# First block's feed-forward: normed rows ahead of the first product, against raw rows with the root joined behind it

**Profile.** One profiled execution on the slowest core, in us unless ns is written; L12 is line 12 of the kernel. 1 busy time (PEld: TensorE's weight loads), 2 busy tenths in 40 slices (PEclk: granted clock), 3 DMA queues, 4 the chain that ended last, 5 costly groups with the idle time before them and its releaser, 6 DMA issues. The chain is left out here.

```text
span 3600.8 us, 46138 instructions
## 1 busy us (share of the span) xinstructions
PE 3417.6 (95%) x17790; PEld 2834.9 (79%) x17790; DVE 1881.0 (52%) x2313; ACT 1354.1 (38%) x1993; POOL 537.2 (15%) x376
## 2 busy tenths in 40 slices
PE   7999989999998998999998999899999999999998
PEld 5776877888777687788876888788888788868887
DVE  5364347777536434777755652533333656655444
ACT  4366234444336623434433443312212344333232
POOL 0031003433103200433311110100000100000000
PEclk9999999999999999999999999999999999999999
DMA  3201323443220123344310001111111011112221
GB/s 132 82 1 60 104 105 140 159 159 114 89 85 1 59 94 117 129 153 151 138 53 18 19 13 71 47 60 69 58 60 69 24 67 52 58 36 90 97 93 70
DMA packets 59473, 287.73 MB, mean 80 GB/s; under 512 B 10816, under 2 KB 12096, under 8 KB 32064
## 3 DMA queue, kind: packets, MB, share of 16 engines
q1 hardware_dynamic: 59328, 285.77, 22.6%
HBM read 283.64 MB, written 2.10 MB: 79 GB/s over the span
## 5 line engine op out<-in xcount | busy, mean ns | idle before, releaser
L162 PE MATMUL ps<-h_hi,w_hi_rest 128*128 128x512 f32 (+1 forms) x1072 | 385.1, 359 | 4.5 <-DVE h_lo L396 4.5
L163 PE MATMUL ps<-h_lo,w_hi_rest 128*128 128x512 f32 (+1 forms) x1072 | 363.3, 354 | 0.0
L1371 POOL TENSOR_TENSOR ada_context<-ada_context,ada_scaled 128x768 f32<-128x768 f32 x112 | 288.3, 2574 | 439.2 <-ACT ada_scaled L1483 434.2
L165 PE MATMUL ps<-h_hi,w_lo_rest 128*128 128x512 f32 (+1 forms) x1072 | 321.9, 355 | 0.0
L151 DVE TENSOR_TENSOR w_lo_mix<-w_raw,w_hi_mix 128x2048 fp32r<-128x2048 f32 x92 | 210.7, 2290 | 190.3 <-ACT w_hi_mix L145 190.3
L162 PE MATMUL ps<-h_hi,w_hi_mix 128*128 128x512 f32 x736 | 290.0, 394 | 14.7 <-DVE h_lo L1544 12.4
L435 POOL TENSOR_TENSOR x<-x,y 128x512 f32<-128x512 f32 (+1 forms) x32 | 62.3, 1947 | 1531.8 <-DVE y L443 1531.8
L163 PE MATMUL ps<-h_lo,w_hi_mix 128*128 128x512 f32 x736 | 288.6, 392 | 0.0
L165 PE MATMUL ps<-h_hi,w_lo_mix 128*128 128x512 f32 x736 | 288.3, 392 | 0.0
L145 ACT ACTIVATE w_hi_rest<-w_raw 128x2048 fp32r<-128x2048 f32 x81 | 154.5, 1909 | 326.7 <-PE ps L165 315.4
L1603 DVE TENSOR_TENSOR y<-ps,y 128x512 f32<-128x512 f32 (+1 forms) x224 | 165.9, 751 | 211.6 <-PE ps L165 211.1
(11 more groups left out here) (405 smaller groups left out, 7502.2 us busy)
## 6 DMA issues: line engine op xcount, KB each, us to landing
w_raw<-in_stream SPq DMA_DIRECT2D x205, 1024.0 KB, 4.9
ada_raw<-in_ada_w SPq DMA_DIRECT2D x128, 384.0 KB, 5.1
cmp_w<-in_cmp_w SPq DMA_DIRECT2D x8, 1024.0 KB, 4.9
mla_raw<-in_stream SPq DMA_DIRECT2D x8, 512.0 KB, 3.6
x<-in_x SPq DMA_DIRECT2D x1, 2048.0 KB, 8.9
out<-x SPq DMA_DIRECT2D x8, 256.0 KB, 2.0
x<-in_ctx SPq DMA_DIRECT2D x1, 1024.0 KB, 11.2
consts<-in_consts SPq DMA_DIRECT2D x1, 768.0 KB, 11.7
```

The source lines that it names most:

```text
L162: pe.matmul(out, whi, xhi, start=start, stop=False)
L163: pe.matmul(out, whi, xlo, start=False, stop=False)
L165: last = pe.matmul(out, wlo, xhi, start=False, stop=stop)
L1371: pool.tensor_tensor(ada.context, ada.context, ada.scaled[:, j % 2, :], ALU.add).then_inc(m["context"], 1)
```

**Old kernel.**

| what | value |
|---|---|
| time, median of 3 executions | 3599.83 us (3599.14 to 3599.87) |
| the profiled execution's own time | 3602.62 us |
| span in its trace | 3600.8 us |
| mean granted TensorE clock | 0.98 |
| PE busy | 3417.6 us (95%) |
| DVE busy | 1881.0 us (52%) |
| ACT busy | 1354.1 us (38%) |
| POOL busy | 537.2 us (15%) |
| hidden tiles leave PSUM on DVE (L1581) | 64 times, median 691 ns, first at 549.1 us |
| the root's rows go to SBUF on ACT (L1473) | twice, at 548.5 and 1455.7 us |

**Task.**

```python
def rms_norm(x, g):
    xf = x.astype(jnp.float32)
    y = xf * lax.rsqrt(jnp.mean(xf * xf, axis=-1, keepdims=True) + RMS_EPS)
    return (y * g.astype(jnp.float32)).astype(x.dtype)

# hybrid_layer, first block: D_MODEL = 1024, D_FF = 4096, SEQ = 512
    ...
    x = x + rms_norm(<attention output> @ w_out, norm_g[1])
    h = rms_norm(x, norm_g[2])
    x = x + rms_norm(jnp.square(jax.nn.relu(h @ w_ff1)) @ w_ff2, norm_g[3])

# second block: the same kind of feed-forward, with shift and scale on h
def sqrelu_mlp(h, w1, w2):
    return jnp.square(jax.nn.relu(h @ w1)) @ w2
```

**Change tried.** The first block's feed-forward takes the path of the second block. The mean square of `x` is summed on TensorE tile by tile, its root is spread, the rows are scaled and split behind it, and the first product waits for these rows. ScalarE takes the hidden tiles out of PSUM with a relu, and VectorE squares them. The second weight unit of the feed-forward is split on VectorE between the residual and the root, where before its high half was made on ScalarE at the end of the projection and its low half on VectorE around the first root. The matmuls of the two products and the loop over the groups stay as they are.

```diff
--- before.py
+++ after.py
@@ -434,15 +434,13 @@
         e.wait_ge(self.scaled, len(self.parts) * (t + 1))
         e.tensor_tensor(self.x[:, t, 0:n.tok], self.x[:, t, 0:n.tok], n.src[:, t, 0:n.tok], ALU.add).then_inc(sem, 1)
 
-    def dve(self, dve, behind=None):
+    def dve(self, dve):
         n = self.norm
-        for t in range(n.kt + 2 if behind else n.kt):
-            if behind and t >= 2:
-                behind(t - 2)
-            for c0, w, scale in self.parts if t < n.kt else ():
+        for t in range(n.kt):
+            for c0, w, scale in self.parts:
                 dve.scalar_tensor_tensor(n.src[:, t, c0:c0 + w], n.src[:, t, c0:c0 + w], scale[:, t:t + 1],
                                          n.rb[:, c0:c0 + w], ALU.mult, ALU.mult).then_inc(self.scaled, 1)
-            if t % 2 and t < n.kt:
+            if t % 2:
                 self.add(dve, t - 1, self.even)
 
     def pool(self, pool):
@@ -1253,7 +1251,7 @@
     return n0 + UNITS_MERGE
 
 
-def stage_project(nc, k, name, stream, n0, xhi, xlo, y, tok, last_unit, y_norm, split=0, pause=8, beyond=False):
+def stage_project(nc, k, name, stream, n0, xhi, xlo, y, tok, last_unit, y_norm, split=0, pause=8):
 
 
 
@@ -1298,15 +1296,13 @@
                 act.activation(y[:, j, 0:tok], k.ps[:, base:base + tok], ACT.Copy).then_inc(taken, 1)
                 act.wait_ge(taken, j + 1)
                 y_norm.act_square_behind(act, j)
-                if j % 2 and j // 2 + 2 < 5 + beyond:
+                if j % 2 and j // 2 + 2 < 5:
                     split_hi(act, k, n0 + j // 2 + 2, (ready, j + 1))
     return n0 + 4
 
 
 def stage_mlp(nc, k, name, stream, n0, y, hid_hi, hid_lo, tok, post, pre, last_unit, y_norm, post_norm=None,
-              ada=None, root_rows=None):
-
-
+              ada=None):
 
 
 
@@ -1333,10 +1329,6 @@
     T1, T2 = 4, KT
     last_u = n0 + UNITS_FF
     squares = (k.acc, k.diag)
-    behind = root_rows is not None
-    if behind:
-        gains = pre[0][2]
-        raw_hi, raw_lo, rows_done = k.sem(f"{name}_raw_hi"), k.sem(f"{name}_raw_lo"), k.sem(f"{name}_root_rows")
 
     with nc.Block() as block:
         @block.sync
@@ -1376,21 +1368,9 @@
                 n_post.pe_all(pe)
             else:
                 n_post.pe_spread_columns(pe)
-            if behind:
-                unit_ready(pe, k, n0)
-                keep_busy(pe, k, 6, 6)
-                outs = [tile_out(k, j, tok)[1] for j in range(2)]
-                w = [unit_tiles(k, n0, 0, KT, 256, j) for j in range(2)]
-                for i in range(KT):
-                    pe.wait_ge(raw_lo, i + 1)
-                    for j in range(2):
-                        last = mm3(pe, outs[j], *w[j][i], [(k.hhi[:, i, 0:tok], k.hlo[:, i, 0:tok])], i == 0, i == KT - 1)
-                        if i == KT - 1:
-                            last.then_inc(s["ready"], 1)
-            else:
-                n_pre.pe_all(pe, 9)
-                unit_ready(pe, k, n0)
-                first_tiles(pe, k, n0, 256, 2, tok, lambda i: normed.pe_wait(pe, i), s["ready"])
+            n_pre.pe_all(pe, 9)
+            unit_ready(pe, k, n0)
+            first_tiles(pe, k, n0, 256, 2, tok, lambda i: normed.pe_wait(pe, i), s["ready"])
 
             def sum_rows(it, quarter):
                 if quarter == 0:
@@ -1419,14 +1399,7 @@
                     else:
                         pe.wait_ge(s["added"], T2 * it + j - 2 * T1 + 1)
                     _, outs = tile_out(k, j % ring, tok)
-                    if first and behind and j == 2:
-                        w = unit_tiles(k, n, 0, KT, 256, 0)
-                        dense_tile(pe, k, outs, w, k.hhi, k.hlo, tok, None, range(0, 3))
-                        n_pre.pe_column_sums(pe)
-                        dense_tile(pe, k, outs, w, k.hhi, k.hlo, tok, None, range(3, 5))
-                        n_pre.pe_rows(pe)
-                        last = dense_tile(pe, k, outs, w, k.hhi, k.hlo, tok, None, range(5, KT))
-                    elif j < T1:
+                    if j < T1:
                         last = dense_tile(pe, k, outs, unit_tiles(k, n, 0, KT, 256, j % 2), k.hhi, k.hlo, tok)
                     elif j == T1:
                         dense_tile(pe, k, outs, unit_tiles(k, n, 0, 4, 512, 0), hid_hi, hid_lo, tok,
@@ -1463,17 +1436,8 @@
                 n_post.act_all(act)
             else:
                 n_post.act_root_columns(act)
-            if behind:
-                for t in range(KT):
-                    res.wait(act, t)
-                    act.activation(k.hhi[:, t, 0:tok], k.x[:, t, 0:tok], ACT.Copy, scale=gains[:, t:t + 1]).then_inc(raw_hi, 1)
-                    n_pre.act_square_behind(act, t)
-                n_pre.act_root_columns(act)
-                act.wait_ge(n_pre.spread, 1)
-                act.activation(root_rows, n_pre.rb, ACT.Copy).then_inc(rows_done, 1)
-            else:
-                n_pre.act_all(act, res.wait)
-                normed.act(act)
+            n_pre.act_all(act, res.wait)
+            normed.act(act)
 
             def scale_rows(it, j):
                 act.wait_ge(loaded[j], 16 * (it + 1))
@@ -1488,20 +1452,13 @@
                     act.activation(hid_hi[:, j, 0:tok], k.sqt[:, j % 2, 0:tok], ACT.Square).then_inc(s["hid_hi"], 1)
 
                 for j in range(T1):
-                    if behind:
-                        act.wait_ge(s["relu"], T1 * it + j + 1)
-                        if j >= 2:
-                            act.wait_ge(s["hid_lo"], T1 * it + j - 1)
-                        act.activation(squares[j % 2][:, 0:tok], k.sqt[:, j % 2, 0:tok], ACT.Square).then_inc(s["squared"], 1)
-                        hidden_hi(j)
-                    else:
-                        act.wait_ge(s["ready"], (T1 + T2) * it + j + 1)
-                        base, _ = tile_out(k, j % ring, tok)
-
-                        if j >= 2:
-                            act.wait_ge(s["hid_lo"], T1 * it + j - 1)
-                        act.activation(k.sqt[:, j % 2, 0:tok], k.ps[:, base:base + tok], ACT.Relu).then_inc(s["relu"], 1)
-                        hidden_hi(j)
+                    act.wait_ge(s["ready"], (T1 + T2) * it + j + 1)
+                    base, _ = tile_out(k, j % ring, tok)
+
+                    if j >= 2:
+                        act.wait_ge(s["hid_lo"], T1 * it + j - 1)
+                    act.activation(k.sqt[:, j % 2, 0:tok], k.ps[:, base:base + tok], ACT.Relu).then_inc(s["relu"], 1)
+                    hidden_hi(j)
                     if j % 2:
                         split_hi(act, k, n0 + j // 2 + 2, (s["ready"], (T1 + T2) * it + j + 1), it=it, per=4)
                     if ada and j < 3:
@@ -1533,34 +1490,11 @@
 
         @block.vector
         def _(dve):
-            if behind:
-                def weights_lo(half):
-                    c = slice(half * UNIT // 2, (half + 1) * UNIT // 2)
-                    return dve.tensor_tensor(k.wlo[:, (n0 + 1) % 2, c], k.raw[:, (n0 + 1) % 2, c],
-                                             k.whi[:, (n0 + 1) % 2, c].bitcast(F32), ALU.subtract)
-
-                def raw_rest(t):
-                    dve.wait_ge(raw_hi, t + 1)
-                    dve.scalar_tensor_tensor(k.hlo[:, t, 0:tok], k.x[:, t, 0:tok], gains[:, t:t + 1],
-                                             k.hhi[:, t, 0:tok].bitcast(F32), ALU.mult, ALU.subtract).then_inc(raw_lo, 1)
-                    if t:
-                        n_pre.dve_gather(dve, t - 1)
-
-                dve.wait_ge(k.w_hi, n0 + 2)
-                weights_lo(0)
-                n_post.dve_inverse(dve, k.root_cols)
-                weights_lo(1).then_inc(k.w_lo, 1)
-                dve.wait_ge(n_post.spread, 1)
-                res.dve(dve, raw_rest)
-                n_pre.dve_gather(dve, KT - 1)
-                n_pre.dve_inverse(dve, k.root_cols)
-                dve.wait_ge(rows_done, 1)
-            else:
-                n_post.dve_all(dve, None if post_norm is None else k.root_cols)
-                res.dve(dve)
-                split_first(dve, k, n0 + 1, 1)
-                n_pre.dve_all(dve)
-                normed.dve(dve)
+            n_post.dve_all(dve, None if post_norm is None else k.root_cols)
+            res.dve(dve)
+            split_first(dve, k, n0 + 1, 1)
+            n_pre.dve_all(dve)
+            normed.dve(dve)
 
             def latent_rows(it, j):
                 dve.wait_ge(loaded[j], 16 * (it + 1))
@@ -1574,24 +1508,16 @@
 
             def group(it, first, last_group):
                 for j in range(T1):
+                    dve.wait_ge(s["relu"], T1 * it + j + 1)
                     relu, sq = k.sqt[:, j % 2, 0:tok], squares[j % 2][:, 0:tok]
-                    if behind:
-                        dve.wait_ge(s["ready"], (T1 + T2) * it + j + 1)
-                        base, _ = tile_out(k, j % ring, tok)
-                        dve.scalar_tensor_tensor(relu, k.ps[:, base:base + tok], 0.0, root_rows, ALU.max,
```

(15 more changed lines are left out.)

**Estimate beforehand.** TensorE was taken as the limit inside the feed-forward, so only the entry, passed once per layer, counted: 4.0 us later less 6.7 us given back, -2.7 us, giving 3597 us, with 3590 to 3605 as the range.

**Effect.** Run time stayed within half a per cent, down by 0.16%.

| | before | after |
|---|---|---|
| median of 12 executions | 3599.83 us (3596.73 to 3604.72) | 3595.17 us (3590.10 to 3598.38) |
| ratio, 95% interval | | 0.9984 (0.9976 to 0.9992) |
| span in the trace | 3600.8 us | 3591.6 us |
| mean granted clock | 0.98 | 0.985 |
| DVE busy | 1881.0 us | 1921.9 us |

The kernel is 0.16% faster, some 5.8 us (2.9 to 8.6 by the interval); the two medians lie 4.7 us apart. The two profiles lie 9.2 us apart; part of that is chance, as the second profile of before, among the experiments, shows.

A forecast was written before the change was run, and what follows sets the result against it.

The forecast's parts named there:

- The first output tile comes about 2.0 us later per layer: Feed-forward entry, first block: reciprocal of the first root to first output tile grows from 39.64 to 41.58 us; 4.0 us both layers.
- About 6.7 us given back behind that point: Behind the first output tile: idle 0.99 and clock 3.5 us in layer one, idle 2.2 in layer two, no longer lost.
- The loop should keep its time: Feed-forward loop: TensorE busy 50.00 of 50 us; small work swapped between DVE and ACT fills neither, so no time changes.
- The sum: Whole kernel: 4.0 us later at the entries less 6.7 given back, -2.7 us, giving 3597 us.
- The way to be slower: Entry: squares' matmuls at 1.2 GHz lag the residual, ada rows on DVE delay hidden tiles; 3608 us, slower given 0.12.

**Why the prediction had the direction right and the size too small.**

The prediction was 3597 us, 2.7 us faster, with 3590 to 3605 as the range; 3595.17 us was measured, and a ratio of 0.9984 (0.9976 to 0.9992), some 5.8 us (2.9 to 8.6 by the interval). The time lay in the range and within 0.2%, but the gain was about twice the forecast.

**The main cause.** The gain comes from the entry: the old one starts its first product early, but its root is late, and the work that queues behind this root stalls TensorE. The old form sends raw rows to TensorE while the residual is still being added, and every hidden tile then needs the root to leave PSUM. Counted from the column sums of the projection's root, in the first layer, the first product begins 8.6 us behind them in the old form and 21.4 in the new, but the first hidden tile is taken out of PSUM 33.5 us behind in the old form and 32.1 in the new (33.5 and 31.3 in the second layer). The root has to wait for the last tile of `x`. In the old form VectorE makes 8 low halves and 7 sums of squares between the residual's tiles and behind them, and this tile is ready at 24.0 us, against 13.9 in the new form; the second root's own column sums then start at 29.5 us, as they stand behind matmuls of the third hidden tile. So TensorE runs ahead into a queue: it waits 1.79 us for the low half of the third weight unit, 1.0 to 1.5 us for `hid_lo` (the low half of a hidden tile), and in three of the four layers profiled it then ran 6.8 us at 1.2 GHz, with matmuls of 0.63 us for 0.39 us. A second profile of the old kernel repeats these waits. In the new form none of them is left: from the first column sums to the last output matmul of the first group it takes 68.0 and 67.3 us, the old one 70.5 and 69.3 us (70.5 and 70.6 in the second profile).

Three runs bear this out. With the new entry and the old loop (VectorE empties PSUM) the ratio to before was 0.9982 (0.9973 to 0.9991): the entry carries the whole timed gain. This entry is the new order of norm and product together with the moved split of the second weight unit; no run parts the two. With the old entry kept and only the third weight unit split earlier, while the root is on its way, the stretch fell to 66.2 and 65.6 us and the ratio was 0.9987 (0.9978 to 0.9996): what was lost behind the late root was work queued behind it. With the old entry and the root left out altogether, the first hidden tile was taken out at 27.8 us, the stretch was 64.1 and 63.4 us, and the ratio 0.9952 (0.9937 to 0.9967); raw rows are no loss where no root stands behind them, though this kernel had the new loop as well.

**The steps, one by one.**

- *The first output tile comes about 2.0 us later per layer, taken from the second block's feed-forward.* Counted from the reciprocal of the first root this held in the first layer (41.76 us against 39.64) and was 1.4 us in the second (41.00 against 39.58). But the count began too late: this is the step that went wrong. The reciprocal itself moved: before, it stood 2.52 us behind its column sums, as half of a weight unit's split (1.2 us) ran ahead of it on VectorE; after, 1.65 us. From the column sums the first output tile is only 1.25 and 0.55 us later. This term was left out of the sum, 0.87 us a layer.
- *About 6.7 us given back behind that point.* The output tiles of the first group took 28.35 and 27.16 us before and 24.61 and 24.62 after: 6.3 us, and 7.6 us by the second profile of before. This step held, idle time and clock both: in the second layer the 2.2 us read as idle behind the first output tile were 1.47 us for `hid_lo` and 0.73 us for `ada_latent`. The clock was less sure than the sum had it, as the 1.2 GHz stretch came in three of four layers.
- *The loop should keep its time.* It became 0.8 us a layer shorter, 325.4 to 324.6 us for the other seven groups. In the last group TensorE waited 1.1 us for `ada_latent` (rows that VectorE sums for the `ada` product) before and 0.5 us after. The matmuls of the loop stayed, but the order on VectorE did not: the rows for three of the four hidden tiles moved from ahead of the low half to behind it. The first profile already had that wait; a window over 50 us in the middle of the loop, where TensorE is busy throughout, doesn't show it. With the old loop behind the new entry it was back at 1.1 us and the groups at 325.4 us.
- *The sum.* With the measured sizes it is 3.5 us later from the reciprocals, less 1.7 for the reciprocals themselves, 6.3 given back and 1.6 in the loop: 6.1 us faster, or 7.4 by the second profile of the old kernel. Both lie in the interval of 2.9 to 8.6 us; that the first is so close to 5.8 is partly luck, as other stages moved too. The way up to the first layer's column sums took 1.6 to 2.0 us longer in the new kernel's profile, from the program's start on, which no term had and no run explains.
- *The way to be slower: squares summed at 1.2 GHz lag behind the residual.* It did not happen. In the profile after, the granted clock was 1.00 and 0.99 while the squares were summed (523.8 to 532.9 and 1427 to 1436 us), and the last sum waited for GpSimd's last tile of `x`.

The granted clock fell in the old form after its waits, to half (0.50 from 558.8 to 565.6 us), and rose again at 565.5, with no wait since 560.87. The Trainium skill ("TensorE: Matmul & The Clock Gate", Part 1, "What's actually happening") says the same of the mechanism, that "the default state is throttled, and activity releases the throttle"; the trace agrees in both levels, with 0.63 and 0.39 us for the same matmul.

Left open: the profiles of the old form's loop end twice with some 5 to 6 us at 1.2 GHz behind the 1.1 us wait for `ada_latent`, once in the old kernel and once in that with the earlier weight split, out of eight layers that have this wait; none of the four with the 0.5 us wait does. Two in eight against none in four is too few to say that the shorter wait makes that drop rarer. No run tested it.

**What to carry to other kernels.**

Work moved ahead of a late value gains only what its consumers can use: find when the value itself arrives, and whether anything that must follow it (here the split of the next weights) can be done while it is on its way. Count a stage from the last event that the change can't move, and look at its last turn as well as its middle for waits. And look whether the value is needed at all: here relu(a h) squared is a^2 times relu(h) squared for a positive a per token, the second product keeps that factor, and the norm behind it divides it out again up to its epsilon; without the root, and with the new loop, the kernel was 0.48% faster (ratio 0.9952, 0.9937 to 0.9967).

**What the runs showed of the hardware that was not expected.**

In the form after, GpSimd's last addition to `x` and VectorE's work on the weights hold each other up. GpSimd and VectorE in the first layer of after:

```profile
526.45 1.65 POOL L435 TENSOR_TENSOR x<-x,y 128x512 f32<-128x512 f32 x1 [0.26 <-DVE y L441]
528.36 2.78 POOL L435 TENSOR_TENSOR x<-x,y 128x512 f32<-128x512 f32 x1 [0.27 <-DVE y L441]
```

```profile
528.79 1.23 DVE L459 CAST w_hi_mix<-w_raw 128x2048 fp32r<-128x2048 f32 x1
530.06 3.23 DVE L151 TENSOR_TENSOR w_lo_mix<-w_raw,w_hi_mix 128x2048 fp32r<-128x2048 f32 x1
```

The addition beside the cast takes 2.78 us where the one before took 1.65, and the subtraction that begins while the addition runs takes 3.23 us where the same shape takes 2.29 elsewhere. The second layer, and both layers of the run with the new entry and the old loop, show the same 2.78 and 3.23 us. ScalarE waits for that addition 1.56 us ahead of its last square, and the root waits for this square. The Trainium skill ("SBUF — State Buffer", section "SBUF: two separate sides") describes a pair of ports that VectorE and GpSimd share as an exclusive lock: the instruction that starts first has it to its end, and the other is blocked. The subtraction agrees: it overlaps the addition by 1.08 us and is 0.94 us longer. The cast does not: it starts 0.43 us behind the addition and takes its usual 1.23 us, and it is the addition, first to start, that grows, by 1.13 us. Here the measurement decides. Whether the cast moved behind the addition would bring the root earlier was not tried.
